# A hybrid SSM trunk on eight cores: S5's tables beside six direct chunks, and a Strassen double chunk in place of chunks 6 and 7

## The edit

FFN (0, 0) has six direct chunks; its chunks 6 and 7 become a Strassen double chunk, which is a run of its own. The preparation's 96 slots are spread over 72 real ones: `virtual(s)` gives one or two of them for each. Inside the preparation the transposes and rows of TensorE and the copies behind them stand in other slots. VectorE forms the Strassen inputs T and the first weight sums between the down additions of chunk 5. Before S5, SyncE now waits for the Strassen run of the pass before in both halves, sends five tiles and brings four of U before block 0, and the others one per block between the tables.

```diff
-WCHUNKS = {(0, 1): (3,), (1, 0): (3,), ...
+WCHUNKS = {(0, 0): (3,), (0, 1): (3,), (1, 0): (3,), ...
-WRUN = [[(0, 1)], [(1, 0), (1, 1), (2, 0), (2, 1)], [(3, 0), (3, 1)]]
+WRUN = [[(0, 0)], [(0, 1)], [(1, 0), (1, 1), (2, 0), (2, 1)], [(3, 0), (3, 1)]]
...
-        for c in range(8):
+        for c in range(6):
             self.pe_ffn(0, c, 0)
+        self.pe_whalf(0, 0)
         for c in range(6):
             self.pe_ffn(0, c, 1)
...
+    def virtual(s):
+        return range(s * 25 // 18, (s + 1) * 25 // 18)
...
         elif kind == "prep":
-            self.dve_prep(s)
+            for v in self.virtual(s):
+                self.dve_prep(v)
...
-        if it < 4 and k in (10, 12):
-            self.pe_rows(it, (k - 10) // 2)
-        if 0 < it < 5 and k in (1, 2, 3, 4):
-            self.pe_transp(it - 1, k - 1)
+        if 0 < it < 5 and k in (2, 4, 6, 8):
+            self.pe_transp(it - 1, k // 2 - 1)
+        if it < 4 and k in (11, 13):
+            self.pe_rows(it, (k - 11) // 2)
...
         for i, (m, n) in enumerate(DOWN):
-            if i == (22 if (f, h) == (0, 0) and c in (5, 6) else 12) and kind in ("s5", "prep"):
+            if i == 12 and kind in ("s5", "prep"):
                 self.dve_slot(kind, arg, s)
+            if (f, c, h) == (0, 5, 0) and i in (14, 18):
+                if i == 14:
+                    for w in range(2):
+                        V.wait_ge(self.st_mb[w], 16 * 8)
+                        V.wait_ge(self.st_mc[w], 16 * 4)
+                        V.wait_ge(self.st_rp[w], 16 * 4)
+                self.dve_T(0, 0, i // 4 - 3)
+            if (f, c, h) == (0, 5, 0) and i in (21, 23):
+                self.dve_wsums(i // 2 - 10)
             self.dve_add(f, c, h, m, n)
...
     def sp_s5(self, h):
         E = self.nc.sync
-        nrm = 24 * self.ni[(1, h)]
-        if h == 1:
-            E.wait_ge(self.d_x, self.xc[(WFINAL[0], "P4", 0)])
+        E.wait_ge(self.d_x, self.xc[(WFINAL[h], "P4", 0)])
         for b in range(2):
             for kind in ("cs", "mb", "mc", "k"):
                 self.sp_tab(h, b, kind)
-        for ct in range(KT + 1):
-            if ct == 6:
-                E.wait_ge(self.pe_bg, self.bdone("bi", h, 0))
-                self.sp_tab(h, 2, "mb")
-            if ct < KT:
-                ... wait for the normalized tile, send it out (w_xs)
-            if ct >= 1:
-                ... bring tile ct - 1 of U
+        self.sp_xs(h, 0)
+        for ct in range(4):
+            self.sp_xs(h, ct + 1)
+            self.sp_u(h, ct)
         back = 0
         for b in range(NBLK + 1):
-            if 0 < b < NBLK - 2:
+            if b + 2 < NBLK:
                 E.wait_ge(self.pe_bg, self.bdone("bi", h, b))
                 self.sp_tab(h, b + 2, "mb")
+            if b < 4:
+                if b < 3:
+                    self.sp_xs(h, b + 5)
+                self.sp_u(h, b + 4)
             if b >= 1:
                 ...
```

More of the change, by code:

```diff
@@ L47 @@
 LASTGAIN = {1: (0,), 2: (1,), 6: (2,), 7: (3, 4), 8: (5,), 9: (6, 7)}
-WCHUNKS = {(0, 1): (3,), (1, 0): (3,), (1, 1): (0, 1, 2, 3), (2, 0): (0, 1, 2, 3), (2, 1): (0, 1, 2, 3),
+WCHUNKS = {(0, 0): (3,), (0, 1): (3,), (1, 0): (3,), (1, 1): (0, 1, 2, 3), (2, 0): (0, 1, 2, 3), (2, 1): (0, 1, 2, 3),
            (3, 0): (0, 1, 2, 3), (3, 1): (0, 1, 2)}
 WHALF = list(WCHUNKS)
-WRUN = [[(0, 1)], [(1, 0), (1, 1), (2, 0), (2, 1)], [(3, 0), (3, 1)]]
+WRUN = [[(0, 0)], [(0, 1)], [(1, 0), (1, 1), (2, 0), (2, 1)], [(3, 0), (3, 1)]]
 WNORM = {(0, 1): (2, 0), (1, 0): (2, 1), (1, 1): (3, 0), (2, 0): (3, 1), (2, 1): (4, 0), (3, 0): (5, 1), (3, 1): (6, 0)}
@@ L409, in ffn @@
                 ends(("dn", f, c, h, i))
-            if (f, c, h) == (0, 7, 0):
-                for m in range(1, KT):
-                    adds(1, h, m, self.piece[("dn", f, c, h, 0)])
         def wproduct(t, nm, banks=range(2)):
@@ L569, in _number @@
             group(("norm", 0, 0, n), self.a_ln, n + 1)
-        for c in range(8):
+        for c in range(6):
             ffn(0, c, 0)
+        whalf(0, 0)
         for c in range(6):
             ffn(0, c, 1)
+        for m in range(1, KT):
+            adds(1, 0, m, self.piece[("wdn", 0, 0, 3, 0)] + 1 + m // 2)
         glu(0)
@@ L591, in _number @@
         for m in range(1, KT):
-            adds(0, 1, m, self.piece[("dn", 0, 5 if m < 5 else 6, 0, 0)])
+            adds(0, 1, m, self.piece[("gu", 0, 4, 0, 2) if m < 5 else ("gu", 0, 5, 0, 0)])
         def norm(k, h):
@@ L631, in _number @@
         norm(0, 1)
-        norm(1, 0)
-        s5(0)
         self.bneed = {}
-        for run, kh in enumerate(((1, 1), (4, 1), (6, 0))):
+        for run, kh in enumerate(((1, 0), (1, 1), (4, 1), (6, 0))):
             for i in range(2):
@@ L638, in _number @@
             norm(*kh)
-            if run == 0:
-                s5(1)
+            if run < 2:
+                s5(run)
             else:
-                norm(*((5, 0), (6, 1))[run - 1])
+                norm(*((5, 0), (6, 1))[run - 2])
     def sv(self, h, b, i):
@@ L746, in bbank @@
         return self.ps[:, MAINB + g % 2, :]
+    @staticmethod
+    def virtual(s):
+        return range(s * 25 // 18, (s + 1) * 25 // 18)
     @staticmethod
@@ L883, in tabv, with sp_xs, sp_u @@
         return 16 * (h * n + b // 2 + 1)
+    def sp_xs(self, h, ct):
+        E = self.nc.sync
+        E.wait_ge(self.d_norm, 24 * self.ni[(1, h)] + 3 * ct + 3)
+        E.dma_start(out=self.w_xs[ct].rearrange("p t n -> p (t n)"), in_=self.xn[:, h, ct, :]).then_inc(self.st_xs[ct % 2], 16)
+    def sp_u(self, h, k):
+        E = self.nc.sync
+        E.wait_ge(self.st_xs[k % 2], 16 * (4 * h + k // 2 + 1))
+        for t in range(LS):
+            src = self.w_xs[k].rearrange("(g c) t n -> t c g n", c=16)[t]
+            E.dma_start(out=self.U[16 * t:16 * t + 16, 8 * k:8 * k + 8, :], in_=src).then_inc(self.ld_u[k], 16)
     def sp_s5(self, h):
         E = self.nc.sync
-        nrm = 24 * self.ni[(1, h)]
-        if h == 1:
-            E.wait_ge(self.d_x, self.xc[(WFINAL[0], "P4", 0)])
+        E.wait_ge(self.d_x, self.xc[(WFINAL[h], "P4", 0)])
         for b in range(2):
@@ L892, in sp_s5 @@
                 self.sp_tab(h, b, kind)
-        for ct in range(KT + 1):
-            if ct == 6:
-                E.wait_ge(self.pe_bg, self.bdone("bi", h, 0))
-                self.sp_tab(h, 2, "mb")
-            if ct < KT:
-                E.wait_ge(self.d_norm, nrm + 3 * ct + 3)
-                E.dma_start(out=self.w_xs[ct].rearrange("p t n -> p (t n)"), in_=self.xn[:, h, ct, :]).then_inc(self.st_xs[ct % 2], 16)
-            if ct >= 1:
[L901 to L905, removed]
+        self.sp_xs(h, 0)
+        for ct in range(4):
+            self.sp_xs(h, ct + 1)
+            self.sp_u(h, ct)
         back = 0
         for b in range(NBLK + 1):
-            if 0 < b < NBLK - 2:
+            if b + 2 < NBLK:
                 E.wait_ge(self.pe_bg, self.bdone("bi", h, b))
                 self.sp_tab(h, b + 2, "mb")
+            if b < 4:
+                if b < 3:
+                    self.sp_xs(h, b + 5)
+                self.sp_u(h, b + 4)
             if b >= 1:
@@ L1085, in pe_slot @@
         elif kind == "prep":
-            self.pe_prep(s)
+            for v in self.virtual(s):
+                self.pe_prep(v)
         elif kind == "s5":
@@ L1173, in pe_wp5 @@
             if p is None:
-                if f < 2:
+                if (f, h) == (0, 0):
+                    T.wait_ge(self.a_ln, 3 * self.ni[(0, 1)] + 3)
+                elif f < 2:
                     T.wait_ge(self.a_g, 2 * NBLK * (f + 1))
@@ L1417, in pe_prep @@
     def pe_prep(self, s):
-        self.pe_norm(0, 1, s - 82)
+        self.pe_norm(0, 1, s - 87)
         it, k = divmod(s - 16, 16)
@@ L1582, in act @@
         A.activation(T["cs"][:], T["au"][:], AF.Sin, bias=self.halfpi[:], scale=-1.0).then_inc(self.a_c, 1)
-        for c in range(8):
+        for c in range(6):
             self.act_ffn(0, c, 0)
+        self.act_whalf(0, 0)
+        for i in (6, 7):
+            self.act_wsquare(0, 0, 1, i)
         for c in range(6):
@@ L1737, in act_whalf @@
         A = self.nc.scalar
-        k, hn = WNORM[(f, h)]
         for t in self.wrange(f, h):
@@ L1743, in act_whalf @@
                 self.act_wdn(t)
-            if (f, h) == (0, 1) and WU[t][3] == "dn" and WU[t][4] > 0:
+            if f == 0 and WU[t][3] == "dn" and WU[t][4] > 0:
                 for i in (2 * WU[t][4] - 2, 2 * WU[t][4] - 1):
-                    self.act_wsquare(0, 1, 1, i)
-            if (f, h) not in WEARLY and t - WOFF[(f, h)] in WSQ:
+                    self.act_wsquare(0, h, 1, i)
+            if (f, h) in WNORM and (f, h) not in WEARLY and t - WOFF[(f, h)] in WSQ:
                 m = WSQ.index(t - WOFF[(f, h)])
@@ L1752, in act_whalf @@
                     A.wait_ge(self.d_x, self.xdone[(f - 1 + h, 1 - h, m)])
-                self.act_square(k, hn, m)
+                self.act_square(*WNORM[(f, h)], m)
     def act_ffn_last(self):
```

(41 more changed lines are left out.)

## The computation

```python
x = x + 0.5 * _ffn_half(x, norm_g[i, 0], ffn_w_gate_up[i, 0], ffn_w_down[i, 0])   # f = 0 (layer 0), 2 (layer 1)
h = _rmsnorm(x, norm_g[i, 1])
# layer 0: S5 mixer, a diagonal complex recurrence, then gelu and a GLU; layer 1: gated convolution of width 3
x = x + m
x = x + 0.5 * _ffn_half(x, norm_g[i, 2], ffn_w_gate_up[i, 1], ffn_w_down[i, 1])   # f = 1, 3

def _ffn_half(x, g, w_gu, w_down):            # D = 1024, D_FF = 4096
    h = _rmsnorm(x, g)
    gate, up = jnp.split(h @ w_gu, 2, axis=-1)
    return (jax.nn.silu(gate) * up) @ w_down
```

## Baseline

| | |
|---|---|
| times of three runs | 3121.57, 3371.14, 3640.3 us |
| profiled execution: its own time / its span | 3121.28 us / 3120.2 us |
| spans of the eight cores | 3110.8 to 3120.2 us |
| PE busy | 3062.5 us (98%) |
| DVE busy | 2452.6 us (79%) |
| ACT busy | 1108.8 us (36%) |
| longest wait of PE in the first 1000 us after the start | 4.3 us, at 487 us, for DVE's additions to x (line 2085) |

### One profiled run, no edit

How to read it: one execution, slowest core, us unless ns; L and a number is a source line. 1 busy time by engine, 2 the same in 40 slices (tenths; PEclk the granted TensorE clock), 3 DMA queues, 4 the chain that set the end, 5 groups by cost and what they waited for, 6 DMA issues and landing times.

```text
span 3120.2 us, 74002 instructions; the slowest of 8 cores (3110.8 to 3120.2 us)
## 1 busy us (share of the span) xinstructions
PE 3062.5 (98%) x23672; PEld 2269.9 (73%) x23672; DVE 2452.6 (79%) x5502; ACT 1108.8 (36%) x2405; POOL 322.2 (10%) x475
## 2 busy tenths in 40 slices
PE   8999999999999999999999999999999999999998
PEld 6666665666766667888888888888766788888875
DVE  7667767766787768888888888888777788888865
ACT  4222332324413225444344434443212244344325
POOL 0002220000300000000000000000012000000002
PEclk9999999999999999999999999999999999999999
DMA  8755777754578664444444444444444444444444
GB/s 186 158 92 89 115 149 132 142 96 69 105 146 148 110 98 72 75 83 82 82 78 81 81 82 82 82 79 81 73 69 81 74 82 80 82 82 82 82 79 146
DMA packets 197089, 303.62 MB, mean 97 GB/s; under 512 B 97520, under 2 KB 134000, under 8 KB 196720
## 3 DMA queue, kind: packets, MB, share of 16 engines
q0 software_dynamic: 62640, 227.08, 44.6%
q1 hardware_dynamic: 132448, 69.58, 8.9%
q10 hardware_dynamic: 1632, 2.23, 0.3%
HBM read 497.92 MB, written 30.06 MB: 169 GB/s over the span
## 4 chain that ended last, share of the span: by engine, by line
PE 91%; DVE 3%; issue 2%; DMA 2%; ACT 1%; SPq 1%; DVEq 0%; ACTq 0%
PE ps L1106 50%; PE ps L1078 27%; PE ps L1413 9%; PE ps L1556 2%; SPq L905 1%; DMA w_xs<-sb_xn 1%; DMA sb_x<-xT 1%; DVE sb_x L2235 0%; PE ps L1513 0%; PE ps L1500 0%; DMA sb_cs<-w_cs 0%; PE ps L1383 0%; PE ps L1477 0%; DVE sb_st L2395 0%; DVE sb_st L2392 0%
## 5 line engine op out<-in xcount | busy, mean ns | idle before, releaser
L1078 PE MATMUL ps<-sb_xnh,sb_wh 128*128 128x408 f16 (+1 forms) x4176 | 659.7, 318 | 0.0
L1078 PEld LDWEIGHTS ps<-sb_xnh,sb_wh 128*128 128x128 f16 x4176 | 404.0, 98 | 232.0 <-issue 3.0
L1106 PE MATMUL ps<-sb_T,sb_sum 128*128 128x272 f16 x4032 | 522.2, 279 | 7.1 <-ACT ps L1705 7.1
L1106 PEld LDWEIGHTS ps<-sb_T,sb_sum 128*128 128x128 f16 x4032 | 393.1, 98 | 82.8 <-issue 10.3
L953 POOL DMA_DIRECT2D sb_wh<-wpc x339 | 179.6, 530 | 2282.7 <-PE ps L1106 1496.1
L2235 DVE SCALAR_TENSOR_TENSOR sb_x<-ps,sb_x 128x272 f32<-128x272 f32 (+1 forms) x672 | 356.4, 575 | 54.8 <-PE ps L1106 48.0
L1705 ACT ACTIVATE ps<-ps 128x272 f32<-128x272 f32 x504 | 190.2, 381 | 563.6 <-PE ps L1106 451.5
L1106 PE MATMUL ps<-sb_xnh,sb_wh 128*128 128x272 f16 x2688 | 366.2, 279 | 2.4 <-ACT sb_rstd L1681 1.9
L1832 ACT ACTIVATE sb_tmp<-ps 128x408 f32<-128x408 f32 (+1 forms) x264 | 123.3, 472 | 637.5 <-PE ps L1078 629.2
L2075 DVE TENSOR_TENSOR sb_hid<-ps,sb_tmp 128x408 bf16<-128x408 f32 (+1 forms) x264 | 140.2, 533 | 238.6 <-PE ps L1078 172.8
L1413 PE MATMUL ps<-sb_hid,sb_wbf 128*128 128x408 bf16 (+1 forms) x2016 | 316.0, 318 | 4.5 <-DVE sb_x L2085 4.3
(11 more groups left out here) (256 smaller groups left out, 3855.0 us busy)
## 6 DMA issues: line engine op xcount, KB each, us to landing
sb_wh<-wpc POOLq DMA_DIRECT2D x339, 512.0 KB, 6.2
sb_wbf<-wpc POOLq DMA_DIRECT2D x90, 512.0 KB, 7.4
sb_cs<-w_cs SPq DMA_DIRECT2D x20, 408.0 KB, 5.9
sb_x<-xT SPq DMA_DIRECT2D x8, 544.0 KB, 16.3
w_xs<-sb_xn SPq DMA_DIRECT2D x16, 272.0 KB, 5.2
sb_U<-w_xs SPq DMA_DIRECT2D x128, 34.0 KB, 4.2
sb_xn<-w_ys SPq DMA_DIRECT2D x128, 34.0 KB, 4.9
yT<-sb_x SPq DMA_DIRECT2D x8, 544.0 KB, 2.8
```

The source lines that it names most:

```text
L1078: mm = T.matmul(self.bank(g)[:, 0:nsz], w[:, k, :], xn[:, h, k, n0:n0 + nsz], start=(k == 0), stop=(k == KT - 1))
L1106: mm = T.matmul(self.ps[:, base + b, 0:WN], lhs[:, k, :], rhs[k], start=(nm in ("P1", "P5") and k == 0), stop=(k == 3), skip_group_check=True)
```

## A guess before measuring

TensorE, busy in 98% of the span, was taken to bound the kernel, so time comes only from fewer columns or its waits. Terms: 3121 - 5 - 6 + 1 = 3111 us, range 3101 to 3127 us.

## On the chip

The kernel now needs 1.0% more time.

The changed kernel takes 3153.0 us (median of four runs, 3144.6 to 3161.2). Against the kernel before that is a ratio of 1.0104, with a 95% interval of 1.0057 to 1.0151: slower by 1%, outside the range forecast.

What follows compares the result with a forecast made beforehand.

Steps and rivals of the forecast that it cites:

- first term: Last two direct chunks of the first pass (90.6 us) become a Strassen double chunk, estimated 82 us; 5 us gained net.
- 2 us allowed for the entry: Deduction in the first term for another Strassen entry, forming T and the weight sums in the first chunks' tail.
- second term: Six chunks beside the first S5 (297.6 us): placed like those beside the second (290.4 us), they gain 6 us.
- third term: Gate/up parts: table work times 25/18 fills VectorE 24.6 of 27.4 us; barely fits, bursts cost TensorE 1 us.
- strongest way to the other side: VectorE above 90% in gate/up parts: six chunks stretch 3 us each, the entry 4 us, giving 3133 us.

## Afterwards

### Why the prediction was wrong

It forecast 3111 us, 0.3% less, from three terms: 5 us gained by the Strassen double chunk, 6 us gained beside the first S5, and 1 us lost by squeezing the table work of the first pass into fewer slots. The kernel took 3153.0 us, 1% more. The main cause is that the spread of the side work over three quarters of its slots (places between groups of matmuls) moved ScalarE's squares for the normalization of half 1 out of the down part of a chunk and into a gate/up part, where ScalarE waits for GpSimd's additions of them and holds up everything behind it. That chunk, the fifth of the six direct ones (chunk 4), takes 64.4 us in place of 45.5 us, over half of the 34.0 us that the first six chunks lost. With the squares and their additions put back into down parts and nothing else changed, it took 49.6 us, and the kernel 1.0053 (1.0035 to 1.0071) of the kernel before in place of 1.0104 (1.0057 to 1.0151).

**The first term was right in its main part.** The double chunk was estimated at 82 us from the one that the kernel already had; it took 82.2 us, 8.4 us less than the two direct chunks. The 2 us allowed for the entry were too few: TensorE stood 5.8 us at the entry alone, for VectorE's last additions. These stand behind the Strassen input T (two operations of 1.28 us), the sums of the weights (eight of 0.42 us) and four multiplications left over from the normalization.

**The second term was mis-sized: it took one core's wait for the kernel's.** It read 6 us from the six chunks beside the first S5, which took 297.6 us, against 290.4 us beside the second. The 297.6 us were those of the profiled core, which was the slowest partly because of them. The seven other cores of the same execution took 290.9 to 291.8 us. With SyncE's new order of the S5 tiles alone in the kernel before, the time was 0.9999 of it (0.9984 to 1.0013). In the changed kernel the stage takes 290.5 us with either order, but since most cores had this already, the 7 us show only against the profiled core of before.

**The step that failed is the third term,** by which VectorE's table work, grown by 25/18, still fits into a gate/up part of 27.4 us and costs 1 us. It treated the squeeze as a matter of one engine's load in an average gate/up part. The six chunks lost 34.0 us in its place, and the traces and runs part them so:

- Chunk 4, +18.9 us: the squares, of which putting them back took away 14.8 us. VectorE was busy 65% of this chunk; a sum of loads cannot see the cause. Of the 18.9 us, 14.2 are TensorE standing still and 4.7 its longer busy time, at a mean granted clock of 0.89. With the squares put back the clock was 1.00 and the busy time 3.7 us shorter.
- Chunk 5, +10.8 us: TensorE stood 9.7 us in it, 5.8 of them at the entry of the Strassen chunk. The 24 normalizing operations, T and the sums come on top of VectorE's additions; from 318.5 to 337.1 us it was busy 18.0 of 18.6 us. The prediction had VectorE in view only as its strongest way to the other side, as 3 us in each of the six chunks and 4 us at the entry. With the normalizations moved into the Strassen chunk, chunk 5 took 3.8 us less and the Strassen chunk 4.0 us more. The share of T and the sums is read from the timeline; no run moved them.
- Chunks 0 to 3, +4.3 us in all: only this is of the size that the third term described, and 1.9 us of it are in chunk 0. With the squares put back and most of the table arithmetic left out from the second quarter of the tables on, VectorE's busy time fell by 8 to 9 us in each of chunks 2, 3 and 4, and none of them got shorter by more than 0.4 us. So VectorE's load of table products is not what these chunks wait for. Chunks 0 and 1 were not tested.

A term the prediction did not have at all is the meeting of VectorE and GpSimd. The diff pointed at it, by removing a special place for VectorE's slot (before the 23rd down addition in place of the 13th, in the two chunks with squares). In the changed kernel itself one product of 0.28 us took 2.56 us in chunk 4, which is 2.3 us of TensorE's standstill of 11.2 us. It becomes the next cost once the squares stand in down parts: chunk 3 rises by 2.9 us, and this is gone when VectorE's slot is put behind GpSimd's additions. In the kernel before, the same slot moved ahead, into the additions, costs 2.8 us in one chunk. The Trainium skill, SBUF — State Buffer, section "Who interferes with whom", says that a VectorE instruction with two SBUF inputs contends with a GpSimd instruction that reads SBUF, and that one with at most one SBUF input, outside the two-port modes, does not. The traces agree on both: 0.28 us against 1.7 to 2.6 us for products with both inputs in SBUF, and an unchanged 0.58 us for additions of 128x408 with one input in PSUM.

**The rest, 12 to 15 us on the slowest core of the profiled execution,** is on cores 0 and 1 and not on the other six: before the second GLU these two waited 11.9 and 12.0 us for the read back of S5's output, the others at most 2.8 us, and on core 1 the 384 matmuls behind it took 61.9 in place of 59.0 us. With the order of the S5 tiles put back as before, such a wait was still there (up to 11.9 us, on cores 2 and 3 then). Its cause is open. What the traces show is when it comes: in the profiled runs of the changed kernel and its variants, the eight pairs of neighbouring cores (0 and 1, 2 and 3, and so on) with a wait above 3.5 us had all reached the first GLU within 0.5 us of each other; a ninth pair that close waited 2.7 us, and those further apart 3.0 us at most. In the kernel before with the new tile order, two pairs only 0.37 and 0.17 us apart had no such wait before the second GLU, so closeness is not enough. Nothing here was made to test it.

What the squares' move does not explain is also left: with the squares put back chunk 4 stays at 49.6 us, 4 us above the kernel before. With VectorE's slot behind GpSimd's additions it took 51.6 us, in a run in which ScalarE waited 5.0 us for a store to DRAM.

### What to carry to other kernels

When side work is squeezed into fewer slots, ask of each piece where it lands relative to the phases of the main work, before any load is added up: a piece that waits for a third engine belongs where nobody needs its engine, and a scale factor on slot numbers keeps the order but not the phase. A special case that a diff deletes (one slot elsewhere in two chunks) is a fact about some collision; find it before calling it harmless. And take a stage's length from several cores before calling a wait on the slowest one a gain.

### What the runs showed of the hardware

- A VectorE tensor-tensor operation with both inputs in SBUF that meets a running GpSimd addition of 2.5 us lasted 1.66 to 2.56 us in place of 0.16 us (16 columns) or 0.28 us (128 columns), where most of the addition was still to come; the products between two such meetings are at their normal length. A product that met only the end of an addition took 0.50 us.
- ScalarE's loads of its function table took 1.28 us each. In chunk 5 it does two, around the normalization's logarithm and exponential (299.5 and 303.8 us), with silu waiting behind, and VectorE stood 4.9 us for that silu.
- TensorE's granted clock was 1.00 before a standstill of 11.2 us, 0.72 during it and 0.61 in the 5 us behind it; after 11 us at 1.00 it was 0.72 once more for 6 us, behind a wait of only 1.8 us, for which no run shows the cause. Against the same chunk at a clock of 1.00, its busy time was 3.7 us longer. The list of waits shows only the standstill.
- The wait for a read back from DRAM differed by up to 12 us between cores that ran the same program in the same execution.
